# The last two chunks of the input projection as one Strassen unit

### What is the reference?

```python
for l in range(DEPTH):                       # DEPTH = 2
    h = rms_norm(x, attn_pre_g[l])           # (512, 1024)
    proj = h @ w_in[l]                       # (1024, 3080)
    qa, ka, va, qb, kb, vb, f_logit = jnp.split(proj, split_at, axis=-1)
    qa = partial_rotary(qa.reshape(b, s, 2 * N_HEADS_DIFF, HEAD_DIM), cos, sin)
    ka = partial_rotary(ka.reshape(b, s, 2 * N_HEADS_DIFF, HEAD_DIM), cos, sin)
    ...
    oa = diff_attention(qa, ka, va, lam)
    log_f = jax.nn.log_sigmoid(f_logit.astype(f32) + forget_bias[l].astype(f32))
    ob = forgetting_attention(qb, kb, vb, log_f)
    ...
    x = x + rms_norm(mixed @ w_out[l], attn_post_g[l])
    h = rms_norm(x, ffn_pre_g[l])
    y = (jax.nn.silu(h @ w_gate[l]) * (h @ w_up[l])) @ w_down[l]
    x = x + rms_norm(y, ffn_post_g[l])
```

### Which lines change?

Chunks 4 and 5 (`kb` and `vb`) of both layers become one unit: a 2 by 2 block product (token halves by contraction halves by the two column blocks) in seven products instead of eight. Each product is 4 slices, 2 token tiles and 3 matmuls of 128x512. VectorE makes four sums of the token blocks (`wide_tokens`, placed ahead of the copy of chunk 2) and four sums of the weight blocks (three of them in `wide_front`, placed ahead of the copy of chunk 3). The four weight blocks of 1 MB are loaded into buffers of their own once chunk 2 is copied. The lo parts of these weights are made on VectorE instead of GpSimd. The forget logits move between the fifth and the sixth product, their transposes between the sixth and the seventh; the rounding of the first slots of the output projection moves from the start of attention to its units 34 to 37. In the code chunks are numbered from 0.

```diff
-    STAGES += [(f"in{_l}", 6), (f"out{_l}", 2), (f"ffn{_l}", CLASSIC), (f"down{_l}", 6)]
+    STAGES += [(f"in{_l}", 4), (f"out{_l}", 2), (f"ffn{_l}", CLASSIC), (f"down{_l}", 6)]
...
+        V11, V12, V21, V22 = (wide_f(a, 4, CW) for a in (8208, 10384, 24576, 26624))
+        v_t2 = wide_f(21168, 4, CW)
...
+        X_PART = {"A11": (slice(0, 4), slice(0, HALF)), "A12": (slice(4, KD), slice(0, HALF)),
+                  "A21": (slice(0, 4), slice(HALF, SEQ)), "A22": (slice(4, KD), slice(HALF, SEQ))}
+        v_p7 = wide_f(8208 + 2 * CW, 2, CW)
+        pair_hi = [w_hi[:, 2 * n:2 * n + 2].rearrange("p r s n -> p (r s) n") for n in range(2)]
...
+        WIDE_SOURCE = {WIDE_P1: V11, WIDE_P7: V11, WIDE_P6: v_t2, WIDE_P2: V21, WIDE_P5: V12, WIDE_P4: v_t2, WIDE_P3: V22}
...
+            def load_wide(l):
+                stage = f"in{l}"
+                sp.wait_ge(evac[0], SET0[stage][0] + 2)
+                for half, parts in enumerate(((V11, V12), (V21, V22))):
+                    for n, dst in enumerate(parts):
+                        if half:
+                            sp.wait_ge(lo_ready, 4 * (LAP0[stage] + 3) + 2 * n + 2)
+                        sp.dma_start(dst, w_in[l][half * 4 * P:half * 4 * P + 4 * P, (4 + n) * CW:(5 + n) * CW]
+                                     .rearrange("(k p) n -> p k n", p=P)).then_inc(wide_in[half], 16)
+                sp.wait_ge(wu_lo, PRODUCTS * (l + 1))
...
+                    if stage in ("out0", "out1") and isinstance(lap, int) and lap == LAP0[stage]:
+                        act.wait_ge(wu_used, PRODUCTS * int(stage[-1]) + (WIDE_P3 if r < 2 else WIDE_P4))
...
+            def wide_unit(l):
+                def used(product):
+                    act.wait_ge(wu_used, PRODUCTS * l + product)
+                def rounded(product):
+                    pair = (product - 1) % 2
+                    nc.scalar.activation(pair_hi[pair], WIDE_SOURCE[product], ACT.Copy).then_inc(wu_hi, 1)
+                last = LAP0[f"in{l}"] + 3
+                act.wait_ge(ws_made, 4 * (l + 1))
+                for name in ("S3", "S2", "S1", "S4"):
+                    nc.scalar.activation(v_s_hi[name], v_s_f[name], ACT.Copy).then_inc(ws_hi, 1)
+                act.wait_ge(wide_in[0], 32 * (l + 1))
+                act.wait_ge(w_used, 4 * last + 2)
+                rounded(WIDE_P1)
+                act.wait_ge(wt_made, 4 * l + 3)
+                act.wait_ge(w_used, 4 * last + 4)
+                rounded(WIDE_P7)
+                used(WIDE_P1)
+                rounded(WIDE_P6)
+                nc.scalar.activation(PS[:, 2:4, :], PS[:, 0:2, :], ACT.Copy).then_inc(w_p1_put, 1)
+                used(WIDE_P7)
+                act.wait_ge(wide_in[1], 32 * (l + 1))
+                rounded(WIDE_P2)
+                act.wait_ge(wu_lo, PRODUCTS * l + WIDE_P7)
+                nc.scalar.activation(v_p7, PS[:, 6:8, :], ACT.Copy).then_inc(w_p7_out, 1)
+                used(WIDE_P6)
+                rounded(WIDE_P5)
+                nc.scalar.activation(PS[:, 4:6, :], PS[:, 2:4, :], ACT.Copy).then_inc(w_u2_put, 1)
+                used(WIDE_P2)
+                act.wait_ge(wt_made, 4 * l + 4)
+                rounded(WIDE_P4)
+                nc.scalar.activation(KB[:, 0:2, :], PS[:, 0:2, :], ACT.Copy).then_inc(w_c11, 1)
+                used(WIDE_P5)
+                rounded(WIDE_P3)
+                act.wait_ge(f_mm, l + 1)
+                act.wait_ge(wu_lo, PRODUCTS * l + WIDE_P4)
+                nc.scalar.activation(f_rows, PS[0:16, 0, :], ACT.Copy).then_inc(f_copied, 1)
             def attention1(l):
                 stage = f"in{l}"
 
                 with act.Fori(2 if l == 0 else 1, LAPS[stage]) as lap:
                     hi_lap(stage, LAP0[stage] + lap)
-                act.wait_ge(f_mm, l + 1)
-                nc.scalar.activation(f_rows, PS[0:16, 0, :], ACT.Copy).then_inc(f_copied, 1)
+                wide_unit(l)
                 act.wait_ge(f_biased, l + 1)
                 link(nc.scalar.activation(fy[:, 1], fy[:, 0], ACT.Abs))
                 link(nc.scalar.activation(fy[:, 1], fy[:, 1], ACT.Exp, scale=-1.0))
                 nc.scalar.activation(fy[:, 1], fy[:, 1], ACT.Ln, bias=1.0).then_inc(f_log, 1)
-                hi_first(f"out{l}")
...
+                    if 0 <= u - OUT_WEIGHTS_AT < R:
+                        hi_first(f"out{l}", [u - OUT_WEIGHTS_AT])
...
+            def wide_lo(l, product):
+                pair = (product - 1) % 2
+                dve.wait_ge(wu_hi, PRODUCTS * l + product)
+                V.tensor_tensor(pair_lo[pair], WIDE_SOURCE[product], pair_hi[pair].bitcast(F32),
+                                ALU.subtract).then_inc(wu_lo, 1)
+            def wide_tokens(l):
+                dve.wait_ge(ts_lo, TS0[f"in{l}"] + 2 * KD)
+                for name in ("A21", "A22", "A11", "A12"):
+                    ks, tok = X_PART[name]
+                    V.tensor_tensor(v_x[name], xt_hi[:, ks, tok].bitcast(F32), xt_lo[:, ks, tok].bitcast(F32),
+                                    ALU.add).then_inc(wx_made, 1)
+                dve.wait_ge(wx_made, 4 * l + 4)
+                V.tensor_tensor(v_s_f["S1"], v_x["A21"], v_x["A22"], ALU.add).then_inc(ws_made, 1)
+                V.tensor_tensor(v_s_f["S3"], v_x["A11"], v_x["A21"], ALU.subtract).then_inc(ws_made, 1)
+                dve.wait_ge(ws_made, 4 * l + 1)
+                V.tensor_tensor(v_s_f["S2"], v_s_f["S1"], v_x["A11"], ALU.subtract).then_inc(ws_made, 1)
+                dve.wait_ge(ws_made, 4 * l + 3)
+                V.tensor_tensor(v_s_f["S4"], v_x["A12"], v_s_f["S2"], ALU.subtract).then_inc(ws_made, 1)
+                for n, name in enumerate(("S3", "S2", "S1", "S4")):
+                    dve.wait_ge(ws_hi, 4 * l + n + 1)
+                    V.tensor_tensor(v_s_lo[name], v_s_f[name], v_s_hi[name].bitcast(F32), ALU.subtract).then_inc(ws_lo, 1)
+            def wide_front(l):
+                dve.wait_ge(wide_in[0], 32 * (l + 1))
+                wide_lo(l, WIDE_P1)
+                V.tensor_tensor(V12, V12, V11, ALU.subtract).then_inc(wt_made, 1)
+                dve.wait_ge(wide_in[1], 32 * (l + 1))
+                dve.wait_ge(wt_made, 4 * l + 1)
+                V.tensor_tensor(v_t2, V22, V12, ALU.subtract).then_inc(wt_made, 1)
+                dve.wait_ge(wu_lo, PRODUCTS * l + WIDE_P1)
+                dve.wait_ge(wt_made, 4 * l + 2)
+                V.tensor_tensor(V11, v_t2, V11, ALU.subtract).then_inc(wt_made, 1)
+            def wide_unit(l):
+                def used(product):
+                    dve.wait_ge(wu_used, PRODUCTS * l + product)
+                wide_lo(l, WIDE_P7)
+                wide_lo(l, WIDE_P6)
+                dve.wait_ge(wu_lo, PRODUCTS * l + WIDE_P6)
+                V.tensor_tensor(v_t2, V21, v_t2, ALU.subtract).then_inc(wt_made, 1)
+                wide_lo(l, WIDE_P2)
+                wide_lo(l, WIDE_P5)
+                dve.wait_ge(wu_lo, PRODUCTS * l + WIDE_P5)
+                V.memset(VB[:, :, :, HD:HD + 1], 1.0)
+                wide_lo(l, WIDE_P4)
+                used(WIDE_P5)
+                dve.wait_ge(w_p7_out, l + 1)
+                V.tensor_tensor(VB[:, 2:4, :, 0:HD], heads(PS[:, 4:6, :], 8), heads(v_p7, 8), ALU.add).then_inc(w_c22, 1)
+                wide_lo(l, WIDE_P3)
+                dve.wait_ge(f_turned, l + 1)
+                parts = PS[:, 1, 0:T * 16].rearrange("p (t h) -> p t h", h=16)
+                link(V.tensor_tensor(fy[:, 0], parts[:, :, 0:8], fbias[:, l, :].unsqueeze(1).to_broadcast([P, T, 8]), ALU.add))
+                V.tensor_tensor(fy[:, 0], parts[:, :, 8:16], fy[:, 0], ALU.add).then_inc(f_biased, 1)
+                used(WIDE_P4)
+                dve.wait_ge(w_c11, l + 1)
+                dve.wait_ge(w_c22, l + 1)
+                V.tensor_tensor(KB[:, 2:4, :], PS[:, 2:4, :], v_p7, ALU.add).then_inc(evac[0], 1)
+                dve.wait_ge(f_log, l + 1)
+                V.scalar_tensor_tensor(fy[:, 2], fy[:, 0], 0.0, fy[:, 1], ALU.min, ALU.subtract).then_inc(f_gate, 1)
+                used(WIDE_P3)
+                V.tensor_copy(VB[:, 0:2, :, 0:HD], heads(PS[:, 4:6, :], 8)).then_inc(evac[1], 1)
             def attention1(l):
                 stage = f"in{l}"
-                dst = (QA, KA, VA, QB, KB, None)
-                for c in range(6):
-                    if c == 5:
-                        dve.wait_ge(f_turned, l + 1)
-                        parts = PS[:, 1, 0:T * 16].rearrange("p (t h) -> p t h", h=16)
-                        link(V.tensor_tensor(fy[:, 0], parts[:, :, 0:8], fbias[:, l, :].unsqueeze(1).to_broadcast([P, T, 8]), ALU.add))
-                        V.tensor_tensor(fy[:, 0], parts[:, :, 8:16], fy[:, 0], ALU.add).then_inc(f_biased, 1)
-                        dve.wait_ge(f_log, l + 1)
-                        V.scalar_tensor_tensor(fy[:, 2], fy[:, 0], 0.0, fy[:, 1], ALU.min, ALU.subtract).then_inc(f_gate, 1)
+                dst = (QA, KA, VA, QB)
+                for c in range(4):
+                    if c == 2:
```

(86 more changed lines are left out.)

### What did one profiled run look like?

How to read it: one execution, slowest core, us unless ns; L and a number is a source line. 1 busy time by engine, 2 the same in 40 slices (tenths; PEclk the granted TensorE clock), 3 DMA queues, 4 the chain that set the end, 5 groups by cost and what they waited for, 6 DMA issues and landing times.

```text
span 2100.9 us, 31378 instructions
## 1 busy us (share of the span) xinstructions
PE 2056.8 (98%) x12462; PEld 1791.5 (85%) x12462; DVE 1142.4 (54%) x1776; ACT 918.0 (44%) x1564; POOL 597.9 (28%) x438
## 2 busy tenths in 40 slices
PE   7999999999999999999999999999999999999999
PEld 6876789999887876789999887877788889999987
DVE  6417458776305117458776305477576445877700
ACT  4227454446324127454445325445434434445611
POOL 3531130001544431130001543444466431000252
PEclk9999999999999999999999999999999999999999
DMA  5320023232323320023232331311211322333232
GB/s 194 101 90 22 1 91 116 90 117 92 119 91 100 91 80 21 1 91 115 89 118 91 118 93 51 89 52 51 61 51 51 105 97 81 101 101 114 84 114 71
DMA packets 129147, 178.85 MB, mean 85 GB/s; under 512 B 10163, under 2 KB 78062, under 8 KB 129006
## 3 DMA queue, kind: packets, MB, share of 16 engines
q1 hardware_dynamic: 128414, 175.24, 26.5%
q10 hardware_dynamic: 592, 1.64, 0.2%
HBM read 174.76 MB, written 2.10 MB: 84 GB/s over the span
## 4 chain that ended last, share of the span: by engine, by line
PE 42%; issue 42%; POOL 7%; DVE 6%; ACT 2%; DMA 0%; POOLq 0%; DVEq 0%; ACTq 0%
PE PS L1797 10%; PE PS L1799 10%; PE PS L1798 10%; POOL w_lo L651 7%; PE PS L2153 2%; PE PS L2116 2%; PE PS L2273 1%; PE PS L2092 1%; DVE nmax L1405 1%; PE PS L2249 1%; PE PS L2241 1%; PE PS L1851 1%; PE PS L2123 1%; PE PS L2059 0%; PE PS L1803 0%
## 5 line engine op out<-in xcount | busy, mean ns | idle before, releaser
L651 POOL TENSOR_TENSOR w_lo<-R,w_hi 128x1024 fp32r<-128x1024 f32 x168 | 404.2, 2416 | 1197.8 <-ACT w_hi L744 1139.4
L1797 PE MATMUL PS<-w_hi,xt_hi 128*128 128x512 f32 x928 | 374.8, 404 | 11.0 <-DVE R L1606 4.4
L1797 PE MATMUL PS<-xt_hi,w_hi 128*128 128x256 f32 (+1 forms) x1216 | 366.9, 302 | 0.0
L1799 PE MATMUL PS<-w_hi,xt_lo 128*128 128x512 f32 x928 | 363.2, 391 | 0.0
L1798 PE MATMUL PS<-w_lo,xt_hi 128*128 128x512 f32 x928 | 362.5, 391 | 0.0
L1799 PE MATMUL PS<-xt_hi,w_lo 128*128 128x256 f32 (+1 forms) x1216 | 361.4, 297 | 0.0
L1798 PE MATMUL PS<-xt_lo,w_hi 128*128 128x256 f32 (+1 forms) x1216 | 361.2, 297 | 0.0
L744 ACT ACTIVATE w_hi<-R 128x1024 fp32r<-128x1024 f32 (+1 forms) x180 | 182.9, 1029 | 391.3 <-PE PS L1799 391.1
L1797 PEld LDWEIGHTS PS<-xt_hi,w_hi 128*128 128x128 f32 x1216 | 232.8, 191 | 7.0 <-issue 1.0
L1798 PEld LDWEIGHTS PS<-xt_lo,w_hi 128*128 128x128 f32 x1216 | 232.8, 191 | 7.0 <-issue 1.0
L1799 PEld LDWEIGHTS PS<-xt_hi,w_lo 128*128 128x128 f32 x1216 | 232.7, 191 | 6.6
(11 more groups left out here) (301 smaller groups left out, 3542.0 us busy)
## 6 DMA issues: line engine op xcount, KB each, us to landing
R<-in_w_in SPq DMA_DIRECT2D x56, 512.0 KB, 3.7
R<-in_w_down SPq DMA_DIRECT2D x40, 512.0 KB, 3.4
UW<-in_w_gate SPq DMA_DIRECT2D x36, 512.0 KB, 3.9
UW<-in_w_up SPq DMA_DIRECT2D x36, 512.0 KB, 5.0
raw<-in_w_in SPq DMA_DIRECT2D x36, 512.0 KB, 3.6
R<-in_w_out SPq DMA_DIRECT2D x24, 512.0 KB, 3.3
R<-in_w_ffn_down SPq DMA_DIRECT2D x20, 512.0 KB, 3.4
UW<-in_w_ffn_gate SPq DMA_DIRECT2D x18, 512.0 KB, 4.0
```

Source lines behind the costliest of these rows:

```text
L651: nc.gpsimd.tensor_tensor(w_lo[:, r, 0:subs, :], raw_of(stage, lap)[:, r, 0:subs, :], w_hi[:, r, 0:subs, :].bitcast(F32), ALU.subtract).th ...
L1797: mm(out_, a_hi, b_hi, start=start, stop=False, **kw)
L1799: return mm(out_, a_lo, b_hi, start=False, stop=stop, **kw)
```

### How fast was the old version?

| | before |
|---|---|
| time, median of 3 runs | 2103.98 us |
| range of the runs | 2103.14 to 2104.15 us |
| time of the profiled execution | 2102.69 us |
| its span | 2100.9 us |
| TensorE matmuls busy | 2056.8 us (98%) |
| VectorE busy | 1142.4 us (54%) |
| ScalarE busy | 918.0 us (44%) |
| GpSimd busy | 597.9 us (28%) |
| mean share of the DMA engines | 26.5% for the largest queue |

### What did the forecast say?

TensorE was taken to bound the kernel where the change acts. Per layer -5.4 + 7.4 - 1.0 = +1 us, in all +2 us, gave 2106 us, range 2099.5 to 2112.

### Did it help?

Change in run time: +0.78%.

| | before | after |
|---|---|---|
| time, median | 2103.97 us | 2119.24 us |
| ratio to before, all runs | | 1.0078, 95% interval 1.0066 to 1.0089 |
| profiled execution | 2102.69 us | 2119.15 us |
| its span | 2100.9 us | 2117.4 us |
| matmuls | 12462 | 12414 |

The granted clock is the share of TensorE's full clock that it was allowed in a stretch. The ratio takes in all runs; the two medians alone give 1.0073.

A forecast was written before the change was run, and what follows sets the result against it.

The forecast's parts named there:

- The saving: Unit of chunks 4 and 5: 168 matmuls instead of 192, 24 fewer, 5.4 us per layer, 10.9 us in all.
- The wait for the second product: In the unit: first product ends at 113 us, second starts near 118.5 us; TensorE waits about 7 us per layer.
- The chain: Start of the unit: token sums, roundings, copy of chunk 2 to 95 us, weight loads to 108 us, five VectorE operations.
- Attention starts about 1 us sooner: Start of attention: last copy halves and ScalarE's four roundings move away, counted as -1.0 us per layer.
- The strongest way to a slower end: Start of the unit: token sums or loads 2 to 3 us later, both layers; second product waits 10 us: 2112 us.

### Why was the prediction wrong?

The forecast was 2106 us, no real change; the kernel took 2119.24 us. The main cause of the slowdown is that the four weight blocks are loaded too late. Their loads wait for the copy of chunk 2, which VectorE makes only behind the token sums, so they start at 94.8 us; TensorE then stands still for 7.1 us in layer 0 and 6.6 us in layer 1 ahead of the first two products, and the second of them runs partly at half the clock. With the loads moved behind the copy of chunk 1, and nothing else, the kernel took 2098.38 us: 20.9 us less, and less than before the change.

The forecast had the wait in its sum and still fell 13.2 us short. Two of its terms failed. Attention was booked as 1.0 us shorter per layer and came out 2.25 and 3.55 us longer, a miss of 7.8 us over the two layers; and each product was taken at the full clock, so that the two projections, booked 2.0 us longer each, came out 4.00 and 4.61 us longer, a miss of 4.6 us. A further 1.5 us lay in the third layer, which the forecast left out.

- **The saving, 5.4 us per layer: right.** With the loads early the two projections were 5.27 and 5.26 us shorter than before the change.
- **The wait for the second product, about 7 us per layer: right, in size and in cause.** The forecast had the first product 1.5 to 2 us late and the second starting at 118.5 us; measured were 1.4 us and 118.6 us in layer 0. The chain was as described: token sums stretched where GpSimd works (one 128x1024 sum took 3.42 us, its neighbours 1.21 to 1.23 us), roundings, the copy, the loads, six VectorE operations. The Trainium skill, "SBUF — State Buffer", section "SBUF: two separate sides", says that a VectorE operation with two inputs in SBUF and a GpSimd operation that reads SBUF share one pair of ports under an exclusive lock, which the first to start keeps for its whole length. The trace agrees: the sum began at 79.97 us, 0.2 us after this GpSimd operation, and ended 1.1 us behind it.

```profile
79.79 2.51 POOL L700 TENSOR_TENSOR w_lo<-R,w_hi 128x1024 fp32r<-128x1024 f32 x1 [2.08 <-ACT w_hi L795]
```

- **The term that was missing: the clock.** The forecast took each product as 5.4 us. After a 5.7 us wait the second product took 7.5 us in layer 0 and 8.5 us in layer 1, against 5.5 us for the third. When the wait was filled with 24 matmuls per layer whose result is thrown away, the granted clock stayed at 1.00, the product took 5.8 us, and the kernel 2112.82 us. So the wait itself was priced right, and what it did to the work behind it was left out: 2.0 and 3.0 us.
- **"Attention starts about 1 us sooner, because the last copy halves and ScalarE's four roundings move away": right for the start, wrong as the sum.** It did start 0.9 us sooner, and TensorE's wait of 0.7 us for VectorE's last copy was gone. But the forecast counted the roundings as gone, while they had only moved into units 34 to 37, where TensorE's next step waits for ScalarE: 1.4 us per layer, which came back when they were spread over ScalarE's idle times. And GpSimd's lo parts moved with them, ahead of the squares that VectorE needs: VectorE waited 3.1 us, and attention lost 1.7 us in layer 0 and 3.0 us in layer 1, where about 1.4 us of it were slow matmuls behind a further fall of the clock. With GpSimd's order changed back alone the kernel took 2112.52 us. With the loads early, GpSimd's order changed back and the roundings spread, attention was 0.91 and 1.02 us shorter than before the change: the -1.0 us was there, hidden under what the moved work cost.
- **The third layer, +1.5 us: not foreseen.** Its code is not touched. There TensorE waits 4.0 us in both kernels; in the slice of 10 us around the end of that wait the granted clock was 0.83 before and 0.67 after, and the same work behind it took 8.47 us before (1504.08 to 1512.55 us) and 9.98 us after (1518.99 to 1528.97 us), which is nearly all of the difference. What decides how long the clock stays low stays open: with the loads early alone the stretch was 378.27 us, with early loads, GpSimd's old order and the roundings spread 376.90 us, before the change 376.69 us.

The strongest way to a slower end had been named as a second product that waits 10 us. It waited 5.7 us; what the forecast missed came from the slow matmuls behind the wait and from attention, not from a longer wait. With loads early, GpSimd's order changed back and the roundings spread over ScalarE's idle times the same seven products gave 2091.86 us, 11.4 us less than before.

### What carries over to other kernels?

When a saving on the busiest engine needs sums and loads ahead of it, trace the chain back to the first load and ask what that load really waits for: here one wait, moved to the copy of the chunk before, by which the first buffers were already free, turned +0.78% into -0.19%. Price a new wait of TensorE with the slow matmuls behind it, not only with its own length. Work that is moved out of the way lands somewhere; follow it, and what the engine behind it (here GpSimd) does in program order, to its new place.

### What did the runs show of the hardware?

- The same 5.7 us wait cost 2.0 us of half-clock matmuls in one layer and 3.0 us in the other, and a wait of 1.6 us in attention was followed by slow matmuls in layer 1 of the change (about 1.4 us) and by none in its layer 0. A fall of the clock can so not be read from the length of a wait alone.
- 24 matmuls per layer whose result is thrown away, put into a wait, kept the clock up and made the second product start only 0.15 us later in layer 0. The kernel with them was 6.4 us faster; 4.6 us of that lie in the projections, the rest mostly in an attention stage whose clock happened not to fall.
- The third layer, with its code unchanged, took between 376.69 and 378.27 us in six profiled executions of six kernels. Between the kernels before and after, nearly all of the difference lay behind one wait of the same length, where the clock stayed low for longer. A difference of 1.6 us in a stage that a change does not touch says little of the change.
